# Two transformer blocks with attention and experts: first modulation by rows, relative bias in 16 copies, gates and merged attentions kept with features on partitions

**Profiler page.** One profiled execution on the slowest core, in us unless ns is written; L12 is line 12 of the kernel. 1 busy time (PEld: TensorE's weight loads), 2 busy tenths in 40 slices (PEclk: granted clock), 3 DMA queues, 4 the chain that ended last, 5 costly groups with the idle time before them and its releaser, 6 DMA issues.

```text
span 1471.8 us, 14428 instructions
## 1 busy us (share of the span) xinstructions
PE 1047.4 (71%) x5781; PEld 509.1 (35%) x5781; DVE 466.2 (32%) x950; ACT 166.9 (11%) x409; POOL 56.0 (4%) x87
## 2 busy tenths in 40 slices
PE   4999999998999888564664665645646656456466
PEld 2768655343455553121221212212212222122121
DVE  1336487442356454111211212112112122121121
ACT  0132222012232220000000000000000000000000
POOL 4000211002002000000000000000000000000000
PEclk9899999999999999786887878868878888688788
DMA  9956666656634649999999999999999999999996
GB/s 334 369 199 228 229 229 227 224 78 207 228 115 145 264 176 414 427 428 428 429 427 427 427 429 429 428 428 429 428 428 428 429 429 427 430 428 428 428 426 256
DMA packets 82509, 506.67 MB, mean 344 GB/s; under 512 B 5590, under 2 KB 10990, under 8 KB 58788
## 3 DMA queue, kind: packets, MB, share of 16 engines
q1 hardware_dynamic: 78880, 496.22, 82.5%
q0 software_dynamic: 3520, 9.86, 2.9%
q10 hardware_dynamic: 68, 0.02, 0.0%
HBM read 502.58 MB, written 3.51 MB: 344 GB/s over the span
## 4 chain that ended last, share of the span: by engine, by line
PE 48%; DMA 43%; DVE 4%; SPq 3%; issue 1%; ACT 1%; DVEq 0%
DMA flex<-in_w_dram 25%; DMA arena<-in_w_dram 16%; PE ps L520 15%; PE ps L999 9%; PE ps L1024 6%; PE ps L509 6%; DMA ring<-in_w_in_dram 2%; SPq L380 2%; PE ps L974 1%; PE ps L757 1%; PE ps L1042 1%; SPq L386 1%; DMA x_sb<-in_x_dram 1%; PE ps L472 1%; PE ps L641 1%
## 5 line engine op out<-in xcount | busy, mean ns | idle before, releaser
L999 PE MATMUL ps<-arena 128*32 128x512 f32 x768 | 262.0, 669 | 100.0 <-DMA flex<-in_w_dram 98.7
L999 PE MATMUL ps<-ring,arena 128*32 128x512 f32 x1024 | 262.4, 671 | 94.4 <-DMA arena<-in_w_dram 92.4
L520 PE MATMUL ps<-ring,flex 128*128 128x512 f32 (+1 forms) x496 | 217.4, 592 | 6.6 <-DMA ring<-in_w_in_dram 5.5
L1024 PE MATMUL ps<-arena 128*32 128x512 f32 x384 | 145.8, 731 | 65.9 <-DMA flex<-in_w_dram 65.2
L1024 PE MATMUL ps<-ring,arena 128*32 128x512 f32 x512 | 146.1, 733 | 63.4 <-DMA arena<-in_w_dram 62.6
L520 PEld LDWEIGHTS ps<-ring,flex 128*128 128x128 f32 x496 | 93.9, 194 | 110.9 <-issue 102.6
L999 PE MATMUL ps<-flex,arena 128*32 128x512 f32 x256 | 132.0, 675 | 0.0
L999 PEld LDWEIGHTS ps<-ring,arena 128*32 128x32 f32 x1024 | 67.4, 122 | 173.9 <-issue 171.2
L999 PEld LDWEIGHTS ps<-arena 128*32 128x32 f32 x768 | 60.8, 122 | 181.9 <-issue 177.6
L1996 DVE TENSOR_TENSOR arena<-ps,grow 128x1024 f32<-128x1024 f32 x15 | 18.4, 1224 | 260.8 <-PE ps L1024 260.8
L509 PE MATMUL ps<-flex,ring 128*128 128x256 f32 x384 | 91.8, 398 | 3.5 <-ACT flex L1094 3.5
(11 more groups left out here) (385 smaller groups left out, 1039.6 us busy)
## 6 DMA issues: line engine op xcount, KB each, us to landing
ring<-in_w_dram SPq DMA_DIRECT2D x92, 2048.0 KB, 19.8
arena<-in_w_dram SPq DMA_DIRECT2D x69, 2048.0 KB, 24.1
flex<-in_w_dram SPq DMA_DIRECT2D x23, 2048.0 KB, 28.6
ring<-in_w_ada_dram SPq DMA_DIRECT2D x18, 2048.0 KB, 9.1
ring<-in_w_in_dram SPq DMA_DIRECT2D x17, 2048.0 KB, 10.7
ring<-in_w_out_dram SPq DMA_DIRECT2D x4, 2048.0 KB, 9.1
ring<-in_w_dram SPq DMA_DIRECT2D x16, 512.0 KB, 11.8
arena<-in_w_dram SPq DMA_DIRECT2D x12, 512.0 KB, 11.8
```

The source lines that it names most:

```text
L520: mm = pe.matmul(ps[:, b, 0:n], lhs3[:, c, i * P:(i + 1) * P], rhs[:, c, :], start=c == 0, stop=c == kc_ - 1, skip_group_check=True)
L999: mm = pe.matmul(ps[32 * e:32 * e + 32, g, :], xe3[:, c, 32 * e:32 * e + 32], mslot(slots[e])[:, c * W5:(c + 1) * W5], start=c == 0, stop= ...
L1024: mm = pe.matmul(ps[32 * e:32 * e + 32, 2 + n, :], actT3[:, j, 32 * e:32 * e + 32], mslot(slots[e])[:, o:o + W5], start=j == 0, stop=j == ...
```

**Timings so far.**

| what | value |
|---|---|
| measured, median of 3 runs | 1472.68 us (1468.54 to 1473.43) |
| the profiled execution | 1473.55 us, span 1471.8 us |
| busy over the span | PE 1047.4 us, DVE 466.2 us, ACT 166.9 us, POOL 56.0 us |
| 20 to 40 us | PE busy 14.11 us, granted clock 0.97, DMA share 1.05, 388 GB/s |
| 40 to 60 us | PE busy 19.98 us, granted clock 0.69, DMA share 1.04, 400 GB/s |
| 60 to 80 us | PE busy 20.00 us, granted clock 1.00, DMA share 0.79, 279 GB/s |
| 200 to 250 us | PE busy 50.00 us, DVE busy 41.96 us, DMA share 0.54 |
| 340 to 360 us | PE busy 13.06 us, DMA share 0.86, 291 GB/s |
| transposes of one half of `merged` (8 of 128x128) | 1.04 us |
| 2 MB chunk of `w_in`, median from issue to landing | 10.7 us |

**Task.**

```python
mod = c @ w_ada + b_ada                       # (1, 3072)
shift, scale, gate = split(mod, 3)
h = rmsnorm(x, norm_g) * (1 + scale) + shift
proj = h @ w_in          # q_a k_a v_a z_a q_b k_b v_b z_b (512 each), f (8), g (2048)
y_a = (stick_breaking(q_a, k_a, v_a) * silu(z_a)) @ w_o_sb       # 512 -> 1024
y_b = (forgetting_attention(q_b, k_b, v_b, cumsum(log_f)) * silu(z_b)) @ w_o_fox
gates = sigmoid(g + b_gate).reshape(256, 2, 1024)
merged = gates[:, 0] * y_a + gates[:, 1] * y_b
x = rmsnorm(x + gate * (merged @ w_out), final_g)
# second block:
#   adaptive modulation, sparse attention with rel_bias[bucket(distance)] added to the logits
#   (8 heads), short convolution, w_out_2, then 64 experts of which each token takes 2
```

**Patch.**

- The first modulation loads four chunks of 256 rows by 2048 columns of `w_ada`, each as two DMAs of 128 rows, behind `x`. Each 128 rows are multiplied with all 2048 columns as soon as they are there: column group j of TensorE holds the j-th 512 columns, and all accumulate in one bank. One copy to `modt` and four products follow.
- The evictions into `hT` go chunk by chunk for both tiles, and the first unit takes the chunks in the order in which ScalarE and VectorE finish them.
- The gate units and the two output products are stationary units. The gate bias becomes a per-partition bias of ScalarE's exponential, the merged result is written straight to `hT`, and its transposes are gone. The transposes of the normalised stream are moved inside later units.
- The bias is stored in 16 copies and read back by eight DMAs of 16 partitions each; GpSimd's clears wait for the last eviction of `hT`.

```diff
-        bias_dram = nc.dram_tensor("bias_dram", [P, H, BM], F32).ap()
+        bias_dram = nc.dram_tensor("bias_dram", [BROWS, H, BM], F32).ap()      # BROWS = 16
...
-        chunks = [colchunk(ada, n * W5) for n in range(4)]
+        chunks = [(ada[k * 2 * P:(k + 1) * 2 * P, 0:4 * W5].rearrange("(c p) n -> p c n", p=P), (2, 4 * W5)) for k in range(4)]
...
+            sp.dma_start(x3, t["x"][0].rearrange("(i p) d -> p i d", p=P)).then_inc(ld_x, 16)
+            for k in range(4):
+                sp.dma_start(cview(k)[:, 0:1, :], chunks[k][0][:, 0:1, :]).then_inc(ada_in[k], 16)
+                sp.dma_start(cview(k)[:, 1:2, :], chunks[k][0][:, 1:2, :]).then_inc(ring_in[k], 16)
...
-            for n in range(4):
-                mod_product(n, 4, mod_raw)
-                pe.wait_ge(mod_ok, n + 1)
-                for m in range(4):
-                    mm = pe.matmul(ps[:, 0, 4 * n + m:4 * n + m + 1], modt[:, m * P:(m + 1) * P],
-                                   cst[:, C_INV:C_INV + 1], start=True, stop=True)
-                mm.then_inc(ab_done, 1)
+            for c in range(DC):
+                pe.wait_ge((ada_in, ring_in)[c % 2][c // 2], 16)
+                for j in range(4):
+                    mm = pe.matmul(ps[32 * j:32 * j + 32, 4, :], c32[:, c * 32:(c + 1) * 32],
+                                   cview(c // 2)[:, c % 2, j * W5:(j + 1) * W5], start=c == 0, stop=c == DC - 1,
+                                   skip_group_check=True)
+                if c % 2:
+                    mm.then_inc(mod_raw, 1)
...
+            pe.wait_ge(mod_ok, 1)
+            for m in range(4):
+                mm = pe.matmul(ps[:, 0, m:16:4], modt[:, m * P:(m + 1) * P], cst[:, C_ID:C_ID + P:32], start=True, stop=True)
+            mm.then_inc(ab_done, 1)
+            FIRST_ORDER = [0, 4, 1, 5, 2, 6, 3, 7]
+            def stationary_unit(n, half, between=None, moving=hT3, kc_=DC):
...
-                    for c in range(DC):
+                    for c in (FIRST_ORDER if kc_ == DC else range(kc_)):
+                        if units[0] == 1 and m2 == 0:
+                            pe.wait_ge(*first_ready(c))
...
-                    if q in (0, 1, 3, 4, 5, 7):
+                    if q not in (2, 6):
                         stationary_unit(n, half, between)
...
-            for i in range(TI):
-                for n in range(2):
-                    token_unit(yT3[0], i, cview(WO)[:, :, n * W5:(n + 1) * W5], 4)
-                    if 2 * i + n < 3:
-                        gate_row(2 * i + n + 1)
+            for j in range(4):
+                stationary_unit(WO, j, moving=yT3[0], kc_=4)
+                if j < 3:
+                    gate_row(j + 1)
... (the second output product likewise; to_features(mg3, ...) is gone)
+            chunk_in(WOUT)
+            pe.wait_ge(mg_ok, 3)
+            token_unit(hT3, 0, cview(WOUT), DC, between=lambda: pe.wait_ge(mg_ok, 4))
+            chunk_in(WOUT + 1)
+            token_unit(hT3, 0, cview(WOUT + 1), DC)
+            token_unit(hT3, 1, cview(WOUT), DC)
+            token_unit(hT3, 1, cview(WOUT + 1), DC, between=lambda: to_features(xn3, 0, 3))
...
-                    token_unit(hT3, i, cview(KV + k), DC, chunks[KV + k][1][1])
-                    if i == k == 0:
-                        to_features(xn3, 1, 6)
+                    token_unit(hT3, i, cview(KV + k), DC, chunks[KV + k][1][1],
+                               between=(lambda: to_features(xn3, 1, 4)) if i == 0 and k == 1 else None)
... ScalarE, units 16 to 23
-                        act.wait_ge(unit_free[u % 2], u // 2 + 1)
-                        gq = g3[:, u % 2, (q - 8) * W5:(q - 7) * W5]
-                        act.activation(gq, gq, ACT.Exp, scale=-1.0).then_inc(e_sig, 1)
+                        for m2 in range(2):
+                            c = 2 * (u - 16) + m2
+                            ins = act.activation(gate(u - 16)[:, m2 * 256:(m2 + 1) * 256],
+                                                 ps[:, u % 2, m2 * 256:(m2 + 1) * 256], ACT.Exp, scale=-1.0,
+                                                 bias=bgn[:, c:c + 1])
+                        ins.then_inc(unit_free[u % 2], 1)
... VectorE, merged
+                    m = hT[:, j * W5:(j + 1) * W5]
+                    if b == 0:
+                        dve.tensor_tensor(m, gate(j), ps[:, u % 2, :], ALU.mult).then_inc(unit_free[u % 2], 1)
... GpSimd
-                           bass.AP(tensor=bR.tensor, offset=bR.offset, ap=[bR.ap[0], [0, P], [1, BM]])).then_inc(st_bias, 16)
+                           bass.AP(tensor=bR.tensor, offset=bR.offset, ap=[bR.ap[0], [0, BROWS], [1, BM]])).then_inc(st_bias, 16)
             pool.wait_ge(st_bias, 16)
             pool.wait_ge(x_ok, 1)
-            pool.dma_start(B, bass.AP(tensor=bias_dram.tensor, offset=P - 1, ap=[[H * BM - 1, P], [BM, H], [1, BW]])) \
-                .then_inc(ld_bias, 16)
+            for q in range(0, P, BROWS):
+                pool.dma_start(B[q:q + BROWS], bass.AP(tensor=bias_dram.tensor, offset=P - 1 - q,
+                                                       ap=[[H * BM - 1, BROWS], [BM, H], [1, BW]])).then_inc(ld_bias, 16)
+            pool.wait_ge(htv_done, HTV_LAST)                                    # HTV_LAST = 4
             for a in (X, HTv, Vbd, Pc, kcT):
                 pool.memset(a, 0.0).then_inc(pad_ok, 1)
```

More of the change, by code:

```diff
@@ L40 @@
 RING = 4
+BROWS = 16
+HTV_LAST = 4
 GROUPS = 3
@@ L125, in build @@
         pcol = sb("pcol", 3 * DC)
+        bgc = sb("bgc", 2 * DC)
+        bgn = sb("bgn", 2 * DC)
         rbx = sb("rbx", 8)
@@ L143, in build @@
         gates = ar(8192, 4096)
-        bg = ar(12288, 2048)
         fg = ar(14336, 1024)
-        merged = ar(4096, 2048)
         B = ar(0, H * BW).rearrange("p (h f) -> p h f", h=H)
@@ L208, in landed @@
             return k * (16 * GROUPS) + 16 * (fill + 1)
+        ada_in = [sem(f"ada_in{s}") for s in range(RING)]
+        h0_a, h0_v = sem("h0_a"), sem("h0_v")
         ring_in = [sem(f"ring_in{s}") for s in range(RING)]
@@ L232, in build @@
         names = ("f_e f_l f_lf ya_ok mg_ok x_ok sq_ok qk_ok cp_T cp_X cp_h cp_e cp_H cp_w2 cp_v cp_k cp_z cp_s "
-                 "cp_x cp_p cp_n cv_w cv_w2 rb_ok pad_ok att_ok ld_bg").split()
+                 "cp_x cp_p cp_n cv_w cv_w2 rb_ok pad_ok att_ok ld_bg bg_ok").split()
         (f_e, f_l, f_lf, ya_ok, mg_ok, x_ok, sq_ok, qk_ok, cp_T, cp_X, cp_h, cp_e, cp_H, cp_w2, cp_v, cp_k, cp_z,
-         cp_s, cp_x, cp_p, cp_n, cv_w, cv_w2, rb_ok, pad_ok, att_ok, ld_bg) = [sem(n) for n in names]
+         cp_s, cp_x, cp_p, cp_n, cv_w, cv_w2, rb_ok, pad_ok, att_ok, ld_bg, bg_ok) = [sem(n) for n in names]
         (r_lg, r_s, r_e, r_A, r_rk, r_nb, r_st, r_ci, r_it, ids_ok, r_rn, r_xn) = [
@@ L323, in build, with gate @@
         xn3 = xn[:].rearrange("p (i d) -> p i d", i=TI)
-        g3 = gates.rearrange("p (i n) -> p i n", i=TI)
-        mg3 = merged.rearrange("p (i n) -> p i n", i=TI)
+        def gate(j):
+            return gates[:, j * W5:(j + 1) * W5]
         sz3 = [s.rearrange("p (i n) -> p i n", i=TI) for s in sz]
@@ L365, in _ @@
             sp.dma_start(cst[:, 0:2 * P], t["constants"][:, 0:2 * P]).then_inc(ld_id, 16)
[L366 to L370, removed]
+            sp.dma_start(x3, t["x"][0].rearrange("(i p) d -> p i d", p=P)).then_inc(ld_x, 16)
+            for k in range(4):
+                sp.dma_start(cview(k)[:, 0:1, :], chunks[k][0][:, 0:1, :]).then_inc(ada_in[k], 16)
+                sp.dma_start(cview(k)[:, 1:2, :], chunks[k][0][:, 1:2, :]).then_inc(ring_in[k], 16)
+            for n in range(RING, NCH):
+                sp.wait_ge(*read_by[n - RING])
                 sp.dma_start(cview(n), chunks[n][0]).then_inc(ring_in[n % RING], 16)
@@ L488, in _, with first_ready @@
             pe.wait_ge(c1_ok, 1)
-            for n in range(4):
-                mod_product(n, 4, mod_raw)
-                pe.wait_ge(mod_ok, n + 1)
-                for m in range(4):
-                    mm = pe.matmul(ps[:, 0, 4 * n + m:4 * n + m + 1], modt[:, m * P:(m + 1) * P],
-                                   cst[:, C_INV:C_INV + 1], start=True, stop=True)
-                mm.then_inc(ab_done, 1)
-                if n < TI:
-                    to_features(xn3, n, n + 1)
-                if n == 2:
+            for c in range(DC):
[6 more added lines that the diff above has]
+                    mm.then_inc(mod_raw, 1)
+                if c in (3, 4):
+                    to_features(xn3, c - 3, c - 2)
+                if c == 5:
                     pe.wait_ge(ld_rowsB, 16 * 11)
                     pe.transpose(ps[:, 7, 0:116], rowsB[0:116, :], cst[0:116, C_ID:C_ID + 116]).then_inc(cols_tr, 1)
-            def stationary_unit(n, half, between=None):
+            pe.wait_ge(mod_ok, 1)
[3 more added lines that the diff above has]
+            FIRST_ORDER = [0, 4, 1, 5, 2, 6, 3, 7]
+            def first_ready(c):
+                if c % 4 == 3:
```

(117 more changed lines are left out.)

**Forecast.** TensorE was taken as the bound from 40 to 350 us, expert-weight DMA after 550 us. Terms -6.5 + 2.5 - 1.9 - 8, about -14 us, plus a microsecond or so, gave 1458 us; 8 in 10 between 1450 and 1466.

**Effect.** Change in run time: -1.2%.

The kernel after took 1455.28 us (median of 4 runs, 1451.01 to 1458.06), beside 1473.06 us for the kernel before (4 runs, 1468.54 to 1477.38): a ratio of 0.9881, 95% interval 0.9858 to 0.9904, or 17.8 us less. The profiled execution of after was the fastest of its four (1451.01 us, span 1449.3 us), so the traces lie 22.5 us apart, 4.7 us more than the medians; the difference is the spread of the runs.

The account below looks back on a forecast made before the run.

Parts of the forecast that it names:

- the start: Before the first projection: multiplying arriving row slices at once starts the first unit near 32.5 us instead of 40.0; 6.5 us off.
- the dearer unit form: Eight gate units and eight output units, each run as two halves of 3.45 and 3.65 us: about 2.5 us more.
- the transposes: Two groups of transposes on TensorE go away with the gates and merged change: about 1.9 us off.
- the wait at the bias store: TensorE's 5.5 us wait for a weight load issued beside the store should go; with the two 1.44 us waits, 8 us off.
- the two hidden waits: Two TensorE waits of 1.44 us, mostly hidden by later transposes of the normalised stream; counted in the 8 us off.
- the further microsecond: In the loads of the first modulation: longer packets of the row slices give a further microsecond or so.
- The first unit runs slowly either way: At the first projection: the first unit takes 9.9 us before and after the change.
- The hidden transposes: Transposes of the normalised stream, placed later, should hide most of two TensorE waits of 1.44 us.
- the held-back clears: GpSimd's clears, held back at the bias stage, are needed only 30 us later and cost nothing.
- No return of the gain: Through to the end of the kernel: what TensorE gains early should reach the end, since its units release the expert loads.
- The strongest case against: Early start becomes projection-weight waits, eight copies contend, costlier units remain: about 1479 us; slower by over 0.3% had chance 0.03.

**Why the prediction was right, and which of its terms were off.**

- **The outcome.** Forecast: 1458 us, a gain of 14 us. Measured: 1455.28 us against 1473.06 us, 17.8 us less, a ratio of 0.9881 (0.9858 to 0.9904). The range and the direction held, but the terms did not come out as forecast. In the two traces, up to 382 us, the start gave 7.3 us (6.5 forecast), the dearer unit form cost 0.5 (2.5 forecast), the transposes gave 1.7 (1.9 forecast), and the wait at the bias store with the slow work after it 7.8 and the two hidden waits 2.9 (8 forecast for both). That the sum came near is partly luck: the start reached its size by another way than the one forecast, and the unit form was too dear in the sum by about as much as the slow work behind the wait was missing.

- **The main cause** of the gain, about half of it, is the bias part: the relative bias stored in 16 copies instead of 128, read back by eight loads, with GpSimd's clears held back. With the bias part alone the kernel took 1464.64 us against 1472.67 us before; with everything but the bias part it took 1464.47 us, 9.2 us more than the whole change. The store of 128 copies (2112 KB) lasted 45.7 us and made a 2 MB weight load last 28.0 us and one of 1120 KB 39.9 us; the store of 16 copies (264 KB) lasted 7.1 us, and the same loads 10.1 and 5.3 us. The load of 28.0 us, for which TensorE waited in the kernel before, was caught twice, though: it was issued beside the store at 327.5 us, and it landed at 355.5 us, 11 us after the store's end, beside the read-back of 1600 KB that GpSimd issued when the store was over, at 344.75 us. This is its row before (KB, us from issue to landing):

```profile
arena<-bias_dram POOLq DMA_DIRECT2D x1, 1600.0 KB, 10.9
```

  With the 16 copies the read-back is issued at 308.0 us and over by about 320. No run separates the two shares of that 5.5 us wait. The store alone is enough for one: with the bias part left out of the whole change, a wait of 5.99 us for the load of 1120 KB ended 1.6 us after the read-back was issued. The prediction named the wait for TensorE, 5.5 us. It left out the lower clock behind the wait. This is the granted clock (third column from the end) of 350 to 360 us, before and after:

```profile
350.00:360.00 10.00, 4.50 (x7) 2.04 (x7) 0.00 (x0) 0.53 (x3) 2.66 (x5) 0.66 0.92 342
```
```profile
350.00:360.00 10.00, 10.00 (x32) 5.89 (x31) 0.99 (x2) 1.64 (x9) 0.00 (x0) 1.00 0.73 238
```

  From the second token tile's transposes to the compression stage it is 36.9 us before and 29.1 us with the bias part alone: 5.5 us of wait and 2.3 us of slower work. The Trainium skill, "TensorE: Matmul & The Clock Gate", section "HAM oscillation — how this bites in real kernels", says that a wait for a DMA can put the engine back to the lower clock; the trace agrees, with 0.66 behind the wait. Between 380 and 400 us the three kernels with 128 copies (the one before, the one with the modulation by rows alone, and the whole change without the bias part) show 0.91, 0.94 and 0.91 again, where one product of 32 instructions takes 8.7 to 8.8 instead of 7.1 us. Of the five with 16 copies three show nothing there, but the whole change without the modulation by rows shows 0.83, and the one with a load of 1 MB put back had 0.91 just before, from 360 to 380 us. So this second dip isn't tied to the store.

- **Why the store slows loads that have nothing to do with it.** The DMA page of the kernel before for 300 to 338 us, in 40 slices of 0.95 us: busy share of the 16 engines in tenths, then GB/s.

```profile
DMA  2654545699963545555354454545539999997454
GB/s 28 60 50 49 58 44 58 79 180 242 245 111 40 58 44 53 53 66 58 40 53 49 58 72 52 68 61 63 81 45 140 241 258 276 252 271 116 53 68 60
```

  Half of the engines are busy and move 40 to 70 GB/s. When a weight load is issued (at 306.0 and 327.5 us), all are busy for some four to seven slices at up to 276 GB/s; then it is half again, and the load hasn't landed. In the seven fast slices from 328.5 us on 1.48 MB went by (their rates times 0.95 us); some 0.3 MB of it was the store's at its usual rate, which leaves little more than half of the load. This reads as a load whose one half is soon through the free engines, while the other half crawls behind the store in the busy ones. The Trainium skill, "DMA: Bandwidth & Descriptors", section "Why a DMA increments its semaphore by 16 and not by 1", says that a transfer is split over the largest number of engines up to 16 that divides the outermost dimension of its source and of its destination. In the store both are the 8 heads, and by that rule it has eight engines; the trace agrees, with a share near one half. No run here had another outermost dimension, so this half of the explanation is argued and not shown.

- **The start was 6.5 us in the prediction,** from the first unit moving to 32.5 to 33 us. That step failed: it moved from 40.0 to 36.5 us only. The last slice of `w_ada` landed at 30.6 us and not at 26 to 28: the DMA engines moved 345 GB/s on the mean up to there, and not the 388 of 20 to 40 us that the estimate went by. Behind it the turn took 1.88 us instead of 1.1, at the lower clock, and the eviction 0.82 instead of 0.4. And the unit's own weights did not land near 33 us: in the two kernels with the modulation by rows but with the gates and merged attentions as before, the first unit waited for them, to 36.1 and 36.8 us. No row stood behind the further microsecond for the longer packets of the row slices; between 20 and 30 us the DMA engines moved 409 GB/s with them and 387 before. In time the modulation by rows gave 4.0 us alone, 6.1 us on top of the bias part (1464.64 to 1458.50 us) and 6.0 us as the last one added (1461.24 to 1455.28 us). In the traces what goes beyond the 3.5 us of the earlier start is the clock; that the times owe their rest to it too is argued and not shown. "The first unit runs slowly either way" was only half of the matter: after it, the next three units took 23.4 us before and 20.8 us in the whole change. Of the five traces with the modulation by rows two have the third projection at 69.8 and 70.2 us, two at 72.0 and 72.7 us with a wait for weights, all four with the higher clock from about 40 us on, and the fifth, with the low clock under the first units, at 74.5 us.

- **The dearer unit form (gates and merged attentions with features on partitions), 2.5 us in the prediction, cost 0.5 us.** It was mis-sized because a half unit of 3.65 us, the form of one that follows other work, was held against a whole unit of 6.87 us that follows another unit. Like with like it is 6.91 against 6.87 us. From the third projection to the sixth of the eight output units it is 217.5 us in the three traces with that form at the full clock and 217.0 us in the two without. To the compression stage it is 292.30 us with the form and 296.85 us without; the 4.55 us are the two groups of transposes gone (1.7 us), the two waits of 1.44 us hidden (2.9 us), the 0.5 us of the form against them, and 0.4 us that were not traced further.

- **The hidden transposes and the held-back clears** went as forecast: in the whole change TensorE has no wait between 322 and 362 us, and the clears at 337.7 us delayed nobody.

- **No return of the gain.** The forecast that TensorE's lead reaches the end held. The lead was 21.5 us in the traces at the first experts' products and 22.5 us at the end.

- **The strongest case against, that the early start turns into waits for projection weights,** is real but small (the 1479 us given for it were not added up from terms). With the modulation by rows and the bias part, but the gates and merged attentions as before, TensorE waited 2.20 us for the second projection's second half at 57.9 us, as did the whole change with a load of 1 MB put back (2.31 us). Keeping the gates with features on partitions takes away the 1 MB load of the gate bias, which the prediction hadn't counted. What that is worth in time could not be resolved (1453.44 us with the load back, 1455.28 us without).

**What to carry to other kernels.**

A wait in a trace costs more than its length where TensorE falls to its lower clock behind it: here 5.5 us of wait were worth 7.8 us in the trace and 8.0 us in the median. One slow side transfer, with the read-back it put off, held back every weight load issued beside it (39.9, 28.0 and 26.7 us to landing), so ask of a load that lands late what else was in flight, and make the side transfer small or early. And when two unit shapes are compared, take both from the same surroundings, because a unit's row is longer where it follows other work (7.06 us against 6.87).

**What was not expected of the hardware.**

- A store of 2112 KB out of 8 partitions moved at 47 GB/s (2112 KB in 45.7 us), and one of 264 KB still took 7.1 us.
- The low stretch of the clock at the start isn't a property of the code. The same start gave 0.84 and 0.69 (40 to 50 and 50 to 60 us) with the modulation by rows alone, and 0.99 and 1.00 with the bias part added, a change that acts only after 290 us; the third projection started at 74.5 and 72.0 us. The Trainium skill, "TensorE: Matmul & The Clock Gate", section "What's actually happening", says that where the clock changes varies from run to run for the same kernel; the traces agree.
- A granted clock of 0.94 turned up between 230 and 290 us in the kernels with the bias part alone and with the modulation by rows alone, and not in the kernel before, under the same dense work, and cost some 3 us (220.4 us instead of 217.0 from the third projection to the sixth of the eight output units). One trace of each of two kernels is therefore not enough to place a gain of 3 us.
